# Bank choice in PSUM, the place of the v matmuls, and the order of some loads, in a four-layer trunk on eight cores

## The edit

A bank is now chosen among those whose reader stands earlier in the order of the work (`drop` at the reader's place), and of these the one that was freed or taken longest ago; every user of PSUM in the layers marks its bank as kept until then. The v matmuls of a tile stand at the head of a slot, ahead of the statistics and the normalisation of the tile before, and a slot has four parts where it had five. The last three `down` tiles of a layer are asked for ahead of the tiles of the next mixer. At the start the small rows of biases and norms are asked for ahead of `x`. The same edit of `keep=True` stands at the banks of z, mix, out, gate, up and y too, which are cut here.

```diff
@@ -72,10 +72,13 @@
 class Ring:
 
 
+
     def __init__(self, n):
         self.n = n
-        self.next = 0
+        self.turn = 0
+        self.since = [0] * n
         self.place = {}
+        self.size = {}
         self.owner = [None] * n
         self.freed = {}
         self.earlier = {}
@@ -84,25 +87,29 @@
     def take(self, owner, freed, n=1, keep=False):
         if owner in self.place:
             return self.place[owner]
-        p = self.next
-        while (n == 2 and p % 2) or p + n > self.n or any(p + q in self.kept for q in range(n)):
-            p = (p + 1) % self.n
-            assert p != self.next, "no buffer is free"
-        self.next = (p + n) % self.n
+        fit = [p for p in range(0, self.n - n + 1, n) if not any(p + q in self.kept for q in range(n))]
+        assert fit, "no buffer is free for %s beside %s" % (owner, [self.owner[q] for q in self.kept])
+        p = min(fit, key=lambda p: max(self.since[p + q] for q in range(n)))
         self.place[owner] = p
+        self.size[owner] = n
         before = []
+        self.turn += 1
         for q in range(n):
             if self.owner[p + q] is not None:
                 before.append(self.freed[self.owner[p + q]])
             self.owner[p + q] = (owner, q)
             self.freed[(owner, q)] = freed[q]
+            self.since[p + q] = self.turn
             if keep:
                 self.kept.add(p + q)
         self.earlier[owner] = before
         return p
 
     def drop(self, owner):
-        self.kept.discard(self.place[owner])
+        self.turn += 1
+        for q in range(self.size[owner]):
+            self.kept.discard(self.place[owner] + q)
+            self.since[self.place[owner] + q] = self.turn
...
@@ -387,32 +394,31 @@
                     load(("v", i, t))
             for tt in cfg.parts(b) + [None] * (b == order[-1]):
                 tb = late.pop() if late else None
-                if tb is not None:
-                    p.v_stats(i, tb)
-                yield
-                if tb is not None:
-                    p.v_norm(i, tb)
-                yield
+                if tt == "s":
+                    plan.v_sample(i)
+                elif tt is not None:
+                    plan.v(i, tt)
                 if tt is not None:
-                    if tt == "s":
-                        plan.v_sample(i)
-                    else:
-                        plan.v(i, tt)
                     p.v_rows(i, tt)
                     late.append(tt)
                 else:
                     for t in range(4):
                         free(("v", i, t))
+                if tb is not None:
+                    p.v_stats(i, tb)
+                yield
+                if tb is not None:
+                    p.v_norm(i, tb)
                 yield
                 if tb is not None:
                     p.v_mix(i, tb)
                 yield
                 if tb is not None:
                     p.v_mixed(i, tb)
-                yield
-                if tb == "s":
+                if tb == 0:
                     p.v_last(i)
-        return each(lambda b: 5 * (tiles(b) + (b == order[-1])))(units)
+                yield
+        return each(lambda b: 4 * (tiles(b) + (b == order[-1])))(units)
...
             plan.pool(i)
             p.pool_prep(i)
+            for t in cfg.ffn_groups[-1]:
+                load(("down", i - 1, t))
             load(("grp", i, 0))
...
             plan.gmlp(i)
             p.gmlp_prep(i)
+            for t in cfg.ffn_groups[-1]:
+                load(("down", i - 1, t))
             for t in range(4):
                 load(("v", i, t))
             load(("u", i, 0))
...
         def v_acc(i, tt, npart):
-            p = bank(("v", i, tt), (sg.v_new, (i, tt)), (sg.v_new, (i, tt)))
+            p = bank(("v", i, tt), (sg.v_new, (i, tt)), (sg.v_new, (i, tt)), keep=True)
...
-                    p = bank(("vmix", i, tt, g // 4), (sg.wk_new, ("vmix", i, tt, g + 3)))
+                    p = bank(("vmix", i, tt, g // 4), (sg.wk_new, ("vmix", i, tt, g + 3)), keep=True)
...
-            p = bank(("u", i, oc, b), (sg.prod, ("u", i, oc, b)))
+            p = bank(("u", i, oc, b), (sg.prod, ("u", i, oc, b)), keep=True)
...
-            p = bank(("down", i, gi, b, oc), (sg.x_new, (("ffn", i, gi), oc, b)))
+            p = bank(("down", i, gi, b, oc), (sg.x_new, (("ffn", i, gi), oc, b)), keep=True)
...
+        def out_add(i, b, oc):
+            banks.drop(("out", i, b, oc))
+
+        def down_add(i, gi, b, oc):
+            banks.drop(("down", i, gi, b, oc))
+
+        def u_mul(i, oc, b):
+            banks.drop(("u", i, oc, b))
+
+        def gate_mul(i, gi, t, fc, b):
+            banks.drop(("gate", i, t, fc, b))
+            banks.drop(("up", i, t, fc, b))
+
+        def z_copy(i, tt):
+            for half in range(2):
+                banks.drop(("z", i, tt, half))
+
+        def mix_copy(i, tt):
+            for quad in range(2):
+                banks.drop(("mix", i, tt, quad))
+
+        def v_norm(i, tt):
+            banks.drop(("v", i, tt))
+
+        def v_mixed(i, tt):
+            for half in range(2 if tt != "s" else 0):
+                banks.drop(("vmix", i, tt, half))
...
@@ -1618,10 +1661,6 @@
 
         def start():
             sync.dma_start(out=cstt[:, :], in_=cst[:, :]).then_inc(*sg.cst_in.up("cst", by=16))
-            sync.dma_start(out=R1[0:NS, :], in_=xs[:, :]).then_inc(*sg.x_in["s"].up("s", by=16))
-            x_tiles(0)
-            sync.dma_start(out=R2[0:1 + NS, :], in_=cc[:, :]).then_inc(*sg.cc_in.up("cc", by=16))
-            x_tiles(1)
             for name, nrows in segs:
                 o, done = cvoff[name], 0
                 while done < nrows:
@@ -1630,6 +1669,10 @@
                     sync.dma_start(out=R3[p0:p0 + n, t * 128:(t + 1) * 128],
                                    in_=srcs[name][done:done + n, :]).then_inc(*sg.cols_in.up(name, done, by=16))
                     done += n
+            sync.dma_start(out=R1[0:NS, :], in_=xs[:, :]).then_inc(*sg.x_in["s"].up("s", by=16))
+            x_tiles(0)
+            sync.dma_start(out=R2[0:1 + NS, :], in_=cc[:, :]).then_inc(*sg.cc_in.up("cc", by=16))
+            x_tiles(1)
 
         def x_late(b, tile):
             w.wait_ge(*sg.slot_in[plan.slot.get(tile, 0)].at(tile))
```

More of the change, by code:

```diff
@@ L389, in units @@
                 tb = late.pop() if late else None
+                if tt == "s":
+                    plan.v_sample(i)
+                elif tt is not None:
+                    plan.v(i, tt)
+                if tt is not None:
+                    p.v_rows(i, tt)
+                    late.append(tt)
+                else:
+                    for t in range(4):
+                        free(("v", i, t))
                 if tb is not None:
@@ L395, in units @@
                 yield
-                if tt is not None:
-                    if tt == "s":
-                        plan.v_sample(i)
-                    else:
-                        plan.v(i, tt)
[L401 to L405, removed]
-                yield
                 if tb is not None:
@@ L411, in units @@
                     p.v_mixed(i, tb)
+                if tb == 0:
+                    p.v_last(i)
                 yield
-                if tb == "s":
-                    p.v_last(i)
-        return each(lambda b: 5 * (tiles(b) + (b == order[-1])))(units)
+        return each(lambda b: 4 * (tiles(b) + (b == order[-1])))(units)
     def u(i):
@@ L1008, in pool_z @@
                 if g % 2 == 0:
-                    p = bank(("z", i, tt, g // 2), (sg.zv_new if g else sg.za_new, (i, tt)))
+                    p = bank(("z", i, tt, g // 2), (sg.zv_new if g else sg.za_new, (i, tt)), keep=True)
                 w.wait_ge(*sg.h_new.at(i, 0, 2 * g + 1, cfg.block_of(tt)))
@@ L1021, in pool_mix @@
             for quad in range(2):
-                p = bank(("mix", i, tt, quad), (sg.wk_new, ("mix", i, tt, quad)))
+                p = bank(("mix", i, tt, quad), (sg.wk_new, ("mix", i, tt, quad)), keep=True)
                 w.wait_ge(*(sg.zv_new if quad else sg.za_new).at(i, tt))
@@ L1103, in outproj @@
             tile = ("out", i, oc // 2)
-            p = bank(("out", i, b, oc), (sg.x_new, (("mix", i), oc, b)))
+            p = bank(("out", i, b, oc), (sg.x_new, (("mix", i), oc, b)), keep=True)
             weights(tile)
@@ L1114, in gate_up @@
             n = blocks[b].n
-            pg = bank(("gate", i, t, fc, b), (sg.sq_new, ("silu", i, t, fc, b)))
+            pg = bank(("gate", i, t, fc, b), (sg.sq_new, ("silu", i, t, fc, b)), keep=True)
             weights(("gate", i, t))
@@ L1121, in gate_up @@
             ins.then_inc(*sg.acc.up("gate", i, t, fc, b))
-            pu = bank(("up", i, t, fc, b), (sg.prod, ("ffn", i, t, fc, b)))
+            pu = bank(("up", i, t, fc, b), (sg.prod, ("ffn", i, t, fc, b)), keep=True)
             weights(("up", i, t))
@@ L1145, in final_turn @@
```

(10 more changed lines are left out.)

## What the kernel has to compute

```python
for i in range(4):
    sh1, sc1, g1, sh2, sc2, g2 = split(silu(c) @ w_ada[i] + b_ada[i], 6)
    h = rmsnorm(x, norm_mix[i]) * (1 + sc1) + sh1
    if i % 2 == 0:                       # pooling mixer
        out = pool_mixer(h, ...) 
    else:                                # gMLP mixer
        u, v = split(h @ w_in, 2)
        v = layernorm(v, ln_g, ln_b)     # over the 1024 columns of a token
        mixed = einsum('gts,bcsgd->bctgd', tril(w_s), chunks(v)) + b_s
        out = (u * mixed) @ w_out
    x = x + g1 * out
    h = rmsnorm(x, norm_ffn[i]) * (1 + sc2) + sh2
    x = x + g2 * ((silu(h @ w_gate[i]) * (h @ w_up[i])) @ w_down[i])
y = rmsnorm(x, norm_final)
```

## The kernel as it stood

| | before |
|---|---|
| time, median of 3 runs | 2898.26 us (2895.91 to 3009.03) |
| the profiled execution | 2901.44 us, its span 2899.9 us |
| spans of the 8 cores | 2881.9 to 2899.9 us |
| mean granted clock of TensorE, per core | 0.950 to 0.953 |
| PE busy | 2627.3 us (91%) |
| DVE busy | 1167.5 us (40%) |
| ACT busy | 774.4 us (27%) |
| mean DMA rate | 57 GB/s |

### One profiled run, no edit

One profiled execution on the slowest core, in us unless ns is written; L12 is line 12 of the kernel. 1 busy time (PEld: TensorE's weight loads), 2 busy tenths in 40 slices (PEclk: granted clock), 3 DMA queues, 4 the chain that ended last, 5 costly groups with the idle time before them and its releaser, 6 DMA issues.

```text
span 2899.9 us, 46582 instructions; the slowest of 8 cores (2881.9 to 2899.9 us)
## 1 busy us (share of the span) xinstructions
PE 2627.3 (91%) x16975; PEld 1545.4 (53%) x16975; DVE 1167.5 (40%) x2413; ACT 774.4 (27%) x1435; POOL 212.0 (7%) x273
## 2 busy tenths in 40 slices
PE   3688999998669999999899899999867999999997
PEld 2555555554545555555555555555444555555554
DVE  0654242424546523223177424242454552322335
ACT  2545101012321630110146510101332162011024
POOL 1110101010000000010100010101000000000000
PEclk7899999998889999999999999999988999999998
DMA  9875444352012433443501543425201241233202
GB/s 177 124 94 89 66 59 72 46 82 43 2 23 44 59 59 59 66 76 49 83 6 24 81 66 59 74 44 86 39 1 23 32 57 30 30 45 44 37 1 118
DMA packets 188182, 164.43 MB, mean 57 GB/s; under 512 B 5235, under 2 KB 149035, under 8 KB 187930
## 3 DMA queue, kind: packets, MB, share of 16 engines
q0 software_dynamic: 165200, 137.77, 33.1%
q1 hardware_dynamic: 22762, 23.67, 2.9%
HBM read 290.34 MB, written 10.67 MB: 104 GB/s over the span
## 4 chain that ended last, share of the span: by engine, by line
PE 81%; DVE 6%; DMA 5%; ACT 4%; issue 3%; SPq 1%; POOL 0%; DVEq 0%; ACTq 0%; POOLq 0%
PE ps L1119 21%; PE ps L1125 21%; PE ps L1137 20%; PE ps L1109 7%; PE ps L1061 5%; DVE wk L1495 2%; DMA wsl<-w_ada 2%; DMA xT<-xp 2%; PE ps L1097 2%; PE ps L960 2%; DMA wsl<-ffn_w_down 1%; DVE small L1473 1%; ACT arena L1251 1%; PE ps L931 1%; DVE tmp L1361 1%
## 5 line engine op out<-in xcount | busy, mean ns | idle before, releaser
L1119 PE MATMUL ps<-hT,wsl 128*128 128x512 bf16 (+3 forms) x3520 | 702.8, 342 | 13.5 <-ACT hT L1215 12.9
L1137 PE MATMUL ps<-wk,wsl 128*128 128x512 bf16 (+3 forms) x3520 | 650.1, 343 | 48.7 <-DMA wsl<-ffn_w_down 30.6
L1125 PE MATMUL ps<-hT,wsl 128*128 128x512 bf16 (+3 forms) x3520 | 694.0, 341 | 0.0
L1539 DVE TENSOR_TENSOR wk<-ps,sq 128x512 bf16<-128x512 f32 (+3 forms) x440 | 258.7, 588 | 969.3 <-PE ps L1125 916.1
L1260 ACT ACTIVATE sq<-ps 128x512 bf16<-128x512 f32 (+3 forms) x440 | 226.1, 514 | 1420.9 <-PE ps L1119 1402.2
L1376 DVE SCALAR_TENSOR_TENSOR xT<-ps,mod,xT 128x512 f32<-128x512 f32 (+2 forms) x640 | 409.5, 641 | 301.5 <-PE ps L1137 229.8
L1137 PEld LDWEIGHTS ps<-wk,wsl 128*128 128x128 bf16 x3520 | 345.6, 99 | 328.3 <-issue 67.1
L1119 PEld LDWEIGHTS ps<-hT,wsl 128*128 128x128 bf16 x3520 | 345.3, 99 | 292.7 <-issue 27.9
L1125 PEld LDWEIGHTS ps<-hT,wsl 128*128 128x128 bf16 x3520 | 347.6, 99 | 275.0 <-issue 5.0
L1109 PE MATMUL ps<-wk,wsl 128*128 128x512 bf16 (+3 forms) x1280 | 251.7, 340 | 1.0 <-DVE wk L1434 1.0
L1188 ACT ACTIVATE sq<-xT 128x512 bf16<-128x512 f32 (+3 forms) x360 | 188.5, 537 | 204.1 <-PE ps L960 123.3
(11 more groups left out here) (100 smaller groups left out, 1055.3 us busy)
## 6 DMA issues: line engine op xcount, KB each, us to landing
wsl<-w_ada POOLq DMA_DIRECT2D x96, 512.0 KB, 11.4
wsl<-ffn_w_gate POOLq DMA_DIRECT2D x44, 512.0 KB, 7.4
wsl<-ffn_w_up POOLq DMA_DIRECT2D x44, 512.0 KB, 8.9
wsl<-ffn_w_down POOLq DMA_DIRECT2D x44, 512.0 KB, 9.1
xT<-xp SPq DMA_DIRECT2D x16, 512.0 KB, 13.6
wsl<-gmlp_w_in POOLq DMA_DIRECT2D x16, 512.0 KB, 9.4
yp<-arena SPq DMA_DIRECT2D x16, 512.0 KB, 2.7
wsl<-pool_w_out POOLq DMA_DIRECT2D x8, 512.0 KB, 10.9
```

What stands on the lines that cost most here:

```text
L1119: ins = pe.matmul(ps[:, pg, 0:n], wcols(("gate", i, t))[:, k, fc * 128:(fc + 1) * 128], hT[:, k, span(b)], start=k == 0, stop=k == 7)
L1125: ins = pe.matmul(ps[:, pu, 0:n], wcols(("up", i, t))[:, k, fc * 128:(fc + 1) * 128], hT[:, k, span(b)], start=k == 0, stop=k == 7)
L1137: ins = pe.matmul(ps[:, p, 0:n], wrows(tile)[:, kk % 2, oc * 128:(oc + 1) * 128], wk[:, kk, span(b)], start=kk == 0, stop=kk == nk - 1)
L1539: dve.tensor_tensor(out=wk[:, wc, span(b)], in0=ps[:, banks.place.get(("up", i, t, fc, b), 0), 0:n], in1=sq[:, sq_ring.place.get(("silu", ...
```

## Timing with the edit

The kernel now needs 4.7% less time.

The kernel took 2761.6 us (median of 4 runs; the profiled execution's span is 2759.9 us). The ratio to the kernel before is 0.9528, 95% interval 0.95 to 0.9556: faster by 4.7%, some 137 us.

What follows compares the result with a forecast made beforehand. The prediction took TensorE, busy for 91% of the span, to bound the kernel. Its terms, 70 (v wait) + 20 (clock) + 25 (down weights) + 5 (start) = 120 us, gave 2898 - 120 = 2778 us, range 2742 to 2835.

Steps and rivals of the forecast that it cites:

- The v wait goes: gMLP mixers: v matmuls stop waiting for the previous tile's normalisation; 70 us of 92.8 gained, mixing matmuls sometimes waiting instead.
- The clock gives 20 us: gMLP mixers: idle time lowers TensorE's clock to 0.89 and 0.90; of some 36 us possible, 20 us counted.
- The down weights give 25 us: Waits for down weights, 30.6 us: asked for first, they find slots that are freed earlier; 25 us counted.
- the mixer's weights, asked for later, give nothing back: Mixer loads behind the down weights: v tiles come last, but are needed only after the first norm.
- The start gives 5 us: Start: 33.3 us wait for small rows; DMA engines nearly full and x put back, so only 5 us counted.
- The strongest way to the other side: Mixers: wait only moves to mixing matmuls, v weights come late, start loses 15 us; about 2905 us, no separate chance.

## Review

### Why the prediction was right, and where a step of it failed

The prediction said 2778 us (2742 to 2835), as a sum of four terms; the kernel took 2761.6 us, and the direction, the size and the main mechanism came out. The main cause of the measured outcome: before, 22 of the 34 v tiles (the v rows of 128 tokens, or of the sample tokens, in a gMLP layer) were given the PSUM pair of the tile just before them, so TensorE stood still until that tile's normalisation had read it. A kernel in which only this pair was kept out of reach, everything else as before, took 0.9642 of the time, 104 us of the 137 us.

- *The v wait goes; of 92.8 us about 70 are gained, the rest comes back at the mixing matmul.* Right in size. With the pair kept alone the idle time of TensorE in the two gMLP layers fell by 70.7 us. About half of what came back lies where the prediction put it: the mixing matmuls waited 11.0 us for the normalisation (2.0 us before), and the v matmuls 10.4 us in short waits for VectorE. The v matmuls at the head of a slot were taken for a cause of their own, and that wasn't shown: the new choice of banks without the new place took 0.9788, with it 0.9645, and the old pointer and the old place with the pair kept 0.9642. What the new place does beside the new choice is that the pair is still marked when the next one is chosen. The new place with the old pointer wasn't run.
- *The clock gives 20 us, of a possible 36.* Mis-sized. With the pair kept alone the same matmuls of the two gMLP layers were busy for 31.8 us less, and the granted clock of these layers went from 0.93 and 0.94 to 0.97 (0.98 with the whole change). Nearly the whole tenth that the windows showed was to be had; apart from those for the down weights, the longest wait of TensorE left in these mixers was 2.4 us. A v tile behind a wait of 4.92 us had taken 6.33 us, one behind none 3.66 us. The Trainium skill, page "TensorE: Matmul & The Clock Gate", section "A second HAM failure mode: psum-queue depth-cycling", tells of a kernel in which small idle times between groups of matmuls, from the cycling of PSUM, let the clock fall again and again. The trace agrees, with these two durations and a granted clock of 0.89 and 0.90 over the windows of the two mixers.
- *The down weights give 25 us.* Right in kind, and the term was too small: with the last three `down` tiles asked for first and nothing else changed, the kernel took 41 us less (0.986). Behind layer 0 the idle time fell by 28.7 us, near the 25. The other 12.4 us were busy time, as the matmuls behind the wait had run at a low clock; this part was put at nothing. That the mixer's weights, asked for later, give nothing back was right: their waits make 1.7 us in all in that kernel.
- *The start gives 5 us.* Wrong, and the only step that failed in sign. The prediction saw that the DMA engines were nearly full and that `x` was pushed back, and still counted a gain. With the small rows first the waits for `x`, `w_ada` and the sample rows grew to 63.8 us, as much as they and the small rows had made with the old order (63.7 us). `x` came in pieces with waits of 13.1, 3.5 and 3.0 us between them, the granted clock stood at 0.50 from 84 to 107 us, and TensorE's busy time up to layer 0's `down` group was 274.7 us against 264.5 us. The whole change with the first loads in the old order took 0.9492 against 0.9528, some 10 us less. These intervals overlap a little, but the busy times of the eight cores don't (260.3 to 266.0 us and 271.7 to 275.4 us).
- *The strongest way to the other side: the loop from mixing matmul to normalisation stays the limit.* It didn't: the mixing matmuls of the kernel after wait 13.4 us for the normalisation, beside 92.8 us that went. Its 2905 us had only one price behind it, 15 us for the start, and can't be added up again.

The sum with the measured terms is 104 + 41 - 10 = 135 us, beside 137 measured. That the forecast of 120 us came so near is in part luck: the clock and the down weights gave some 28 us more than counted, and the start 15 us less.

The Trainium skill, page "Perfetto Trace Analysis", section "Optimization Strategy", says that the same gap again and again on the engine that should be full can mean that there isn't enough PSUM for the next tile. Here the gap was regular (22 waits, the longest 5.2 us) and PSUM was its place, but not its lack: the same eight banks served once the choice was another. The same page of the Trainium skill, section "Matmuls", asks for independent groups of matmuls to go round through different banks; the pointer did go round, and still came back to the same pair.

### What to carry to other kernels

A wait that names the reader of a PSUM bank is to be followed to the allocator: list whose bank each tile takes, count how often it is that of its direct predecessor, and compare with the count of waits; the cure can be a few lines. A buffer that counts as free in the order of the work may be the one that comes free last on the chip, so keep it marked until the next tile has chosen. A wait at a start where the DMA engines are full need not be a gain to be had by asking for that transfer first: here it cost 10 us. And a wait in front of dense matmuls costs its own length plus what the clock takes after it, here 28.7 us and 12.4 us for the down weights.

### What the runs showed of the hardware

That the clock costs so much beside so small waits was not expected. The kernel before spent 77.9 us in v waits of at most 5.2 us each (3.5 us in the mean). Together with 14.9 us at the down matmuls they carried 31.8 us of busy time in the two gMLP layers with them, which went when the waits went. The start shows the same from the other side: with the small rows asked for first the sum of its waits stayed at 63.8 us, and yet TensorE was busy for 10 us longer, as the matmuls between the waits for `x` ran at a granted clock of 0.50, which is the lower of its two levels (1.2 GHz of 2.4). Not settled is why the same start takes longer in one execution than in another: with the old order the medians over the eight cores of the instant at which layer 0's `down` group begins go from 345.8 to 352.7 us.
